# Matmuls of ones in the rounds of a threshold search left out (encoder layer with expert choice, one core)

**Profile.** The page is one execution under the profiler, slowest core; times in us unless marked ns, Lnnn a source line. Parts: engine busy times, 40 slices in busy tenths (PEclk is TensorE's granted clock), DMA queues, the critical chain, the costliest instruction groups (busy, mean ns, idle before and its releaser), DMA issues. The chain is left out here.

```text
span 2485.6 us, 29920 instructions
## 1 busy us (share of the span) xinstructions
PE 2402.3 (97%) x12122; PEld 2013.4 (81%) x12122; DVE 1350.5 (54%) x1521; ACT 1026.3 (41%) x1184; POOL 208.7 (8%) x187
## 2 busy tenths in 40 slices
PE   7999999999999999999988999999999999999995
PEld 7888888888778788888855888888888888888884
DVE  5354444544345455445455666666666666666674
ACT  4432322222135344343422545454545455454553
POOL 0000000000000000000001001111111100111223
PEclk9999999999999999999989999999999999999998
DMA  7743434342432336333033566666666666666785
GB/s 248 266 173 102 153 117 138 117 137 85 169 119 106 132 119 220 119 135 137 18 102 129 186 220 213 222 215 212 218 220 208 196 211 214 218 220 220 255 310 197
DMA packets 267138, 434.75 MB, mean 175 GB/s; under 512 B 15872, under 2 KB 146944, under 8 KB 267056
## 3 DMA queue, kind: packets, MB, share of 16 engines
q1 hardware_dynamic: 235392, 345.56, 41.2%
q0 software_dynamic: 23200, 87.41, 10.9%
q10 hardware_dynamic: 8464, 0.62, 0.3%
HBM read 373.65 MB, written 59.90 MB: 174 GB/s over the span
## 5 line engine op out<-in xcount | busy, mean ns | idle before, releaser
L90 DVE TENSOR_TENSOR w_lo<-w_raw,w_hi 128x2048 fp32r<-128x2048 f32 x300 | 687.1, 2291 | 626.5 <-ACT w_hi L85 625.0
L85 ACT ACTIVATE w_hi<-w_raw 128x2048 fp32r<-128x2048 f32 x300 | 574.5, 1915 | 678.6 <-PE ps L201 596.6
L1843 PE MATMUL ps<-act_hi,w_hi 128*128 128x512 f32 x1024 | 362.8, 399 | 2.7 <-DVE act_hi L1666 2.7
L1843 PE MATMUL ps<-act_lo,w_hi 128*128 128x512 f32 x1024 | 362.0, 398 | 0.2
L199 PE MATMUL ps<-w_hi,q_hi 128*128 128x512 f32 x800 | 314.8, 393 | 17.5 <-DVE vin L1681 15.5
L200 PE MATMUL ps<-w_lo,q_hi 128*128 128x512 f32 x800 | 312.3, 390 | 0.0
L201 PE MATMUL ps<-w_hi,q_lo 128*128 128x512 f32 x800 | 312.1, 390 | 0.0
L1844 PE MATMUL ps<-act_hi,w_lo 128*128 128x256 f32 x1024 | 288.2, 281 | 0.0
L1844 PE MATMUL ps<-act_lo,w_lo 128*128 128x256 f32 x1024 | 287.4, 281 | 0.0
L1843 PEld LDWEIGHTS ps<-act_hi,w_hi 128*128 128x128 f32 x1024 | 193.1, 189 | 50.3 <-issue 2.9
L1843 PEld LDWEIGHTS ps<-act_lo,w_hi 128*128 128x128 f32 x1024 | 192.4, 188 | 48.5 <-DVE w_lo L90 0.5
(11 more groups left out here) (255 smaller groups left out, 3101.0 us busy)
## 6 DMA issues: line engine op xcount, KB each, us to landing
w_raw<-in_moe_w_gate SPq DMA_DIRECT2D x64, 1024.0 KB, 5.3
w_raw<-in_moe_w_up SPq DMA_DIRECT2D x64, 1024.0 KB, 5.3
w_raw<-in_moe_w_down SPq DMA_DIRECT2D x64, 1024.0 KB, 5.1
w_raw<-in_conv_w_in SPq DMA_DIRECT2D x48, 1024.0 KB, 5.2
w_raw<-in_conv_w_out SPq DMA_DIRECT2D x16, 1024.0 KB, 10.6
w_raw<-query_by_keys SPq DMA_DIRECT2D x16, 1024.0 KB, 6.7
w_raw<-values_by_output SPq DMA_DIRECT2D x16, 1024.0 KB, 9.0
h<-in_x SPq DMA_DIRECT2D x6, 2048.0 KB, 9.7
```

The costliest lines, as they stand in the source:

```text
L85: act.activation(self.hi[split], self.raw[raw], ACT.Copy).then_inc(self.hi_done, 1)
L90: dve.tensor_tensor(self.lo[split], self.raw[raw], self.hi[split].bitcast(F32), ALU.subtract).then_inc(self.lo_vector, 1)
L1843: pe.matmul(o, hi[:, k, c], xt[n][:, k, :], start=k == 0, stop=False)
```

**Starting point.**

| | us |
|---|---|
| median of 3 runs | 2487.83 (2486.45 to 2488.55) |
| the profiled execution's own time | 2487.51 |
| its span | 2485.6 |
| TensorE matmul busy | 2402.3 (97%) |
| VectorE busy | 1350.5 (54%) |
| ScalarE busy | 1026.3 (41%) |
| matmuls of ones, line 1782 | 193 of 379 ns (median) |
| mean granted clock of TensorE | 0.987 of full |

**Computes.**

```python
def expert_choice_moe(xn, router, w_gate, w_up, w_down):
    cap = CAPACITY_FACTOR * s // N_EXPERTS                       # 256
    probs = jax.nn.softmax((xn @ router).astype(jnp.float32), axis=-1)
    aff, idx = lax.top_k(jnp.swapaxes(probs, 1, 2), cap)
    xe = xn[bidx, idx]
    hid = jax.nn.silu(jnp.einsum('becd,edf->becf', xe, w_gate)) * jnp.einsum('becd,edf->becf', xe, w_up)
    ye = jnp.einsum('becf,efd->becd', hid, w_down) * aff[..., None].astype(xn.dtype)
    return jnp.zeros_like(xn).at[bidx, idx].add(ye)
```

**Patch.** The call that issues seven matmuls of ones behind the count product of each round is taken out: 15 x 7 = 105 of the 193. Those behind the spread (14), the prefix sum (20), the lists (14) and the index (40) stay.

```diff
                 with pe.Fori(0, ROUNDS) as b:
                     pe.wait_ge(counted, b + 1)
                     pe.matmul(bank(1, 0)[:, 0:3], same_expert[:, :], count, start=True, stop=True).then_inc(totalled, 1)
-                    keep_clock(7)
                 pe.wait_ge(spread_in, 1)
                 pe.matmul(bank(1, 1)[:, 0:E], ones[:, :], spread_rhs, start=True, stop=True).then_inc(spread, 1)
                 keep_clock(14)
```

**Effect.** Run time stayed within half a per cent, up by 0.18%.

| | before | after |
|---|---|---|
| median of 17 runs each, us | 2487.43 (2484.37 to 2489.90) | 2492.27 (2489.89 to 2493.45) |
| ratio after to before, 95% interval | | 1.0018 [1.0011, 1.0025] |
| span of the profiled execution, us | 2485.6 | 2491.2 |
| mean granted clock of TensorE | 0.987 | 0.980 |

The kernel became slower by 0.18%, 4.5 us (2.7 to 6.2 by the interval); the medians lie 4.84 us apart. The forecast was 4.2 us.

The account below looks back on a forecast made before the run. VectorE was taken to bound the search, with shifts ahead of the experts, who keep TensorE full, counted one for one. Rounds 1.7, prefix 2.4, spread -0.1, lists and index 0.2 gave +4.2 us, 2492.0 us, range 2489.0 to 2495.0.

Parts of the forecast that it names:

- The clock does not rise in the search: Threshold search: with only the small count products, TensorE's clock stays at 1.2 GHz throughout; a rise would save 1.5 us, 2486.4 us.
- The rounds: Search rounds: VectorE waits for count sums at half clock, 13 x 0.21 + 2 x 0.61 = 3.95 us against 2.3, +1.7 us.
- The spread: Spread product after the search: gains 0.1 us, having nothing in front of it.
- The prefix product: Behind the 14 ones after the spread: they take about 5.3 us in place of 3.18, prefix product 2.4 us late.
- Lists and index: Lists and index after the prefix sums: may meet the half clock somewhat otherwise, +0.2 us.
- The sum: Whole kernel: 1.7 + 2.4 - 0.1 + 0.2 = +4.2 us, 2492.0 us, 0.17% slower.
- The rival explanation: Search rounds, Theory B of the follow-ups: TensorE starts slowly after each idle wait, whatever its clock; no chance given.

**Why the prediction was right.**

The kernel became slower because TensorE stayed at half clock, 1.2 GHz, through the whole threshold search. That made each of the 15 products of counts 0.2 us longer, and made the 14 matmuls of ones behind the spread hold up the prefix product. The two together cost 3.2 us by the traces of two executions of each kernel; the rest of the difference is not assigned to a cause. The forecast was 2492.0 us with a range of 2489.0 to 2495.0; measured was 2492.27 us (median of 17 runs, 2487.43 before, ratio 1.0018, interval 1.0011 to 1.0025).

**The clock does not rise in the search: right.** The forecast was that the small count products alone leave the clock where the idle time before the search had put it. The granted clock was 0.50 from the first comparison to the end of the search, where in the kernel before it rose to 1.00 after about 4.7 us of matmuls of ones. Seven matmuls of ones of four columns per round, in place of 512, left it at 0.50 and the time at 2490.64 us (ratio 1.0014, 1.0005 to 1.0024), so it was their work and not their presence that counted.

**The rounds, +1.7 us: right.** The forecast took the wait of the very first round before, 0.21 us at half clock, for all 13 rounds that have a norm piece, and 0.61 us for the last two, 3.95 us against 2.3 us. Measured were thirteen waits of 0.21 and two of 0.6, 3.9 and 4.0 us in two traces. The search took 35.7 us against 34.0 (means of two traces), +1.7. Part of the change was a gain: at the start of the search, still at half clock, the ones had made VectorE wait 1.07 us once, and that went.

**The spread, -0.1 us: right.** From the last reading of sums to the copy of the thresholds it took 1.52 us against 1.66: the spread product has no ones ahead of it.

**The prefix product, +2.4 us: mechanism right, size off.** The forecast was that the 14 ones run at half clock until it rises, and that the prefix product stands behind them. Both happened. But the forecast had the clock rise 4.7 us after the first of them, a time taken from the one rise in the search before; in the two traces of the changed kernel it rose after 3.4 and 3.1 us. At half clock one of them starts every 0.43 us, at full clock every 0.21. So 11 of them were forecast at half clock, and 8 and 7 ran so, each 0.21 us later than at full clock. From the copy of the thresholds to that of the prefix sums it took 5.14 and 4.98 us against 3.49 in both traces of the kernel before: +1.6 (mean) in place of +2.4. With the 14 ones taken away as well that stretch was 3.67 us, which shows what held the product; but later stretches took that back and the kernel took 2492.06 us, no less. With seven ones of 512 columns in each of the last four rounds alone the clock was up before the spread, the stretch was 3.49 us again, and the rounds kept their loss; the kernel took 2490.54 us, no gain clear of noise. So what the prefix product costs is shown in its stretch, and not by itself in the time of the kernel.

At half clock the weights of the ones are loaded 0.43 us apart in the trace (at 1281.61, 1282.04 and 1282.46 us in the kernel before). The page "TensorE: Matmul & The Clock Gate" of the Trainium skill gives, in the section "Wait — 56ns, not 53.3ns?", 426.7 ns from start to start for 512 columns at 1.2 GHz, and the trace agrees. The section "What's actually happening" of the same page says that how many matmuls at the start run at the lower clock differs from run to run of one kernel, and the two traces of the changed kernel (8 and 7 at half clock behind the spread) agree with that in a small way.

**Lists and index, +0.2 us: not settled, and small.** From the copy of the prefix sums to the index it took 17.15 and 17.14 us after, 17.15 and 17.95 before. A dip of the clock (a short stretch at 0.50) over the last list product costs 0.8 us. It came in one of the two traces of the kernel before and in neither of the changed one.

**The sum: right in part by luck.** Rounds, spread and prefix came to 3.1 us where 4.0 were forecast, nearly all of the miss in the prefix term; the forecast of 4.2 us fits the measured 4.5 (2.7 to 6.2) because something else filled the place. From the first comparison to the end the two traces of each kernel differ by 3.9 us (1209.8 against 1205.9): 3.1 from rounds, spread and prefix, -0.4 from lists and index, 0.9 from the gathers and the first turn of rows, 0.3 from there to the end. In none of the last three can a dip of the clock that falls by chance be told from an effect of the change, since two executions of the kernel before differ by 0.8, 0.8 and 0.5 us in them. The 4.84 us between the medians leave about 0.9 more. In the traces the search began 2.2 us later on average (1280.2 against 1278.0) though the program ahead of it is unchanged. In the two traces of the kernel before alone it began 3.0 us apart (1279.4 and 1276.5), so chance is enough for that.

The rival explanation was that TensorE is slow to answer after an idle wait, whatever its clock. With three matmuls of ones per round it stood idle 0.48 us before its count in place of 1.8, and the product took 0.58 us all the same, at a clock of 0.50. In the kernel before, at full clock, a product behind 0.44 us of idle time took 0.38 us. With seven of four columns per round the waits stayed at 4.0 us, where the rival had those of the kernel before. It falls.

**What to carry to other kernels.**

Matmuls whose result nobody reads can pay in a stage where two engines take turns and neither is full: here 105 of them, in time in which TensorE had nothing to do, were worth 4.5 us of 2487 (2.7 to 6.2). Before taking them out, read two things: how long the small products take at either level of the clock (0.39 and 0.59 us here) times the exchanges that wait for them, and what stands in the queue behind the stage, since ones that are kept there slow down too and hold up a product that is needed. A few of them may be worth nothing: three per round brought no clock and no time clear of noise (2490.91 us, ratio 1.0018 to the kernel before, as with none), seven brought both.

**What the runs showed of the hardware.**

With three matmuls of 512 columns per round of 2.37 us the profile showed TensorE busy 4.04 of 5 us, and the granted clock stayed at 0.50 for over 30 us; with seven per round it reached 1.00 within the first three rounds and stayed there for the rest of the search. So a high busy share in the profile of a slow engine did not announce a rise here. At half clock a small product counts as busy for 0.59 us in place of 0.39, and three ones for 1.44 us though they start 0.43 us apart.

The same program in two executions had its dips of the clock at other places. One over the last eight list products made VectorE wait 2.8 us for them in place of 2.0. From the first comparison to the end the two differ by 0.65 us (1206.21 and 1205.56), less than the 0.8 us by which two of the stretches between moved, one up and one down.
